# Setup loads of a hybrid encoder block: one contiguous block for the low-rank weights, smaller masks, eight slots for w_ada

### Which function is being tuned?

```python
mod = silu(c) @ w_ada + b_ada                    # D = 1024
shift, scale, gate = split(mod, 3)
h = rmsnorm(x, norm_g) * (1 + scale) + shift     # x: (16, 2048, 1024)
p = h @ w_in                                     # w_in: 1024 x 8224
q, k, v, z_gla, ra_f, ra_b, u, vs, z_gmlp, m_gla, m_gmlp = split(p)   # ra_f, ra_b: 16 columns each
log_a = max(log_sigmoid(ra @ alpha_w + alpha_b) / 16, -1.25)          # forward and backward
o = gla(q, k, v, log_a_f) + flip(gla(flip(q, k, v, log_a_b), strict)) # chunked, masked
y_gla  = (headnorm(o) * silu(z_gla)) @ w_br_gla
y_gmlp = (gelu(u) * spatial_gate(layernorm(gelu(vs))) * silu(z_gmlp)) @ w_br_gmlp
y = x + gate * ((sigmoid(m_gla) * y_gla + sigmoid(m_gmlp) * y_gmlp) @ w_out)
return rmsnorm(y, final_g)
```

### What does the change do?

- The low-rank columns come as one input of 128 x 256 float32, laid out by the host, through SyncE's queue; VectorE then copies them three times into their bf16 buffer. Before, three strided loads with a cast filled it.
- The scan mask is written by two memsets of GpSimd rather than loaded. The triangular mask is loaded for one head (128 x 128) and not four; VectorE's predicated copy in phase 2 reads it four times through a broadcast access pattern.
- w_ada has eight slots, in the buffers of Wv, Wzm, Wqk and Wst, so no load of it waits for TensorE. The first rows of x are loaded after six pieces (before: four), and the other parameters after all eight (before: four). The loads of Wv, Wzm and Wqk wait until TensorE is done with the pieces in their buffers (before: only Wqk's did).

Left out of the diff are the declarations, semaphores and host code.

```diff
--- before.py
+++ after.py
...
@@ -168,12 +169,13 @@
         lnbT = sb(top, "lnbT", [128, 8], F32)
         lorow = sb(top, "lorow", [98, 1], F32)
         i2 = sb(top, "i2", [2, 2], F32)
-        wa = [flat(w).bitcast(F32)[:, k * 2 * D:(k + 1) * 2 * D] for w in (Wst, Wqk) for k in range(2)]
+        wa = [flat(w).bitcast(F32)[:, k * 2 * D:(k + 1) * 2 * D] for w in (Wv, Wzm, Wqk, Wst) for k in range(2)]
         mod = flat(gu)[0:2, :]
         bada2 = flat(qk).bitcast(F32)[0:2, :]
         A4 = [flat(prodT).bitcast(F32)[0:98, dn * 512:(dn + 1) * 512] for dn in range(2)]
         ws32 = T[:].rearrange("p (a b) -> p a b", a=8)
-        msk32 = flat(ktok).bitcast(F32)
+        msk32 = flat(ktok).bitcast(F32)[:, 0:128]
+        ra32 = flat(vb[0]).bitcast(F32)[:, 0:256].rearrange("p (a b) -> p a b", a=8)
         ones32 = Sb[0][:].bitcast(F32)[:, 0:128]
 
         (p_ra, p_vs, p_kt, p_zf, p_zb, p_kv, p_u, p_v, p_zm, p_h, p_sg, p_q, p_k, p_gt) = sems(
...
@@ -288,18 +290,17 @@
         def sp_setup(e):
             e.dma_start(out=scT[:], in_=cT[:, :, :]).then_inc(ld_sc, 16)
             for kc in range(8):
-                if kc >= 4:
-                    e.wait_ge(wa_mm, kc - 3)
-                e.dma_start(out=wa[kc % 4], in_=w_ada[kc * 128:(kc + 1) * 128, 0:2 * D]).then_inc(wa_ld[kc % 4], 16)
-                if kc == 3:
+                e.dma_start(out=wa[kc], in_=w_ada[kc * 128:(kc + 1) * 128, 0:2 * D]).then_inc(wa_ld[kc], 16)
+                if kc == 5:
                     for k in range(2):
                         e.dma_start(out=xt[k], in_=xrows(st1(0)[1], k)).then_inc(x_ld[k], 16)
-                    e.dma_start(out=bada2, in_=b_ada[0:1, 0:2 * D].broadcast_to([2, 2 * D])).then_inc(ld_c, 16)
-                    e.dma_start(out=ngT[:], in_=ngT_d[:, :]).then_inc(ld_c, 16)
-                    e.dma_start(out=i2[:], in_=i2_d[:, :]).then_inc(ld_c, 16)
-                    for dn in range(2):
-                        e.dma_start(out=A4[dn], in_=A4_d[dn][:, :]).then_inc(ld_a4, 16)
-                    e.dma_start(out=lorow[:], in_=lo_d[:, :]).then_inc(ld_a4, 16)
+            e.dma_start(out=bada2, in_=b_ada[0:1, 0:2 * D].broadcast_to([2, 2 * D])).then_inc(ld_c, 16)
+            e.dma_start(out=ngT[:], in_=ngT_d[:, :]).then_inc(ld_c, 16)
+            e.dma_start(out=i2[:], in_=i2_d[:, :]).then_inc(ld_c, 16)
+            e.dma_start(out=ra32.rearrange("p a b -> p (a b)"), in_=w_ra[:, :]).then_inc(ld_wra, 16)
+            for dn in range(2):
+                e.dma_start(out=A4[dn], in_=A4_d[dn][:, :]).then_inc(ld_a4, 16)
+            e.dma_start(out=lorow[:], in_=lo_d[:, :]).then_inc(ld_a4, 16)
             e.dma_start(out=ws32, in_=wsT_d[:, :, :]).then_inc(b_in, 16)
             e.dma_start(out=flat(BB), in_=bs_d[0:1, :].broadcast_to([128, D])).then_inc(b_in, 16)
             e.dma_start(out=lnbT[:], in_=lnbT_d[:, :]).then_inc(b_in, 16)
...
@@ -441,12 +442,11 @@
 
         def pool_setup(e):
             e.dma_start(out=ident[:], in_=ident_d[:, :]).then_inc(ld_id, 16)
-            e.dma_start(out=mask65[:], in_=scan_d[0:1, :].broadcast_to([128, 1040])).then_inc(ld_id, 16)
-            for blk in range(3):
-                e.dma_start(out=Wra[:, :, 32 * blk:32 * blk + 32],
-                            in_=w_in_v[:, :, C_RAF:C_RAF + 32]).then_inc(ld_wra, 16)
             e.memset(RA4[96:98, :], -1.0).then_inc(g_init, 1)
             e.wait_ge(g_init, 1)
+            own_p.mark(e.memset(mask65[:], 1.0))
+            e.wait_ge(own_p.sem, own_p.n)
+            own_p.mark(e.memset(mask65[:].rearrange("p (m t) -> p m t", t=65)[:, :, 0:1], 0.0))
             for dn in range(2):
                 e.memset(flat(L[dn]), 0.0).then_inc(g_init, 1)
             e.memset(ones32, 1.0).then_inc(g_init, 1)
...
@@ -454,11 +454,15 @@
             e.memset(sel[:, 1:3], 0.0).then_inc(g_init, 1)
             e.memset(sel[:, 0:1], 1.0).then_inc(g_init, 1)
             e.memset(sel[:, 3:4], 1.0).then_inc(g_init, 1)
-            e.wait_ge(wa_ld[2], 32)
+            e.wait_ge(wa_ld[6], 16)
             for w, c0, s in ((Wvs, C_VS, ld_wvs), (Wu, C_U, ld_wu), (Wv, C_V, ld_wv), (Wzm, C_ZM, ld_wzm),
                              (Wqk, C_Q, ld_wqk)):
+                if w is Wv:
+                    e.wait_ge(wa_mm, 2)
+                if w is Wzm:
+                    e.wait_ge(wa_mm, 4)
                 if w is Wqk:
-                    e.wait_ge(wa_mm, 8)
+                    e.wait_ge(wa_mm, 6)
                     for n in range(2):
                         e.dma_start(out=w[:, :, H[n]], in_=w_in_v[:, :, c0 + n * 512:c0 + (n + 1) * 512]
                                     ).then_inc((s, ld_wk)[n], 16)
...
@@ -479,9 +483,9 @@
         def pe_setup(e):
             e.wait_ge(sc_rdy, 1)
             for kc in range(8):
-                e.wait_ge(wa_ld[kc % 4], 16 * (kc // 4 + 1))
+                e.wait_ge(wa_ld[kc], 16)
                 for n in range(4):
-                    ins = e.matmul(P[n // 2][0:2, H[n % 2]], lhsT=scT[:, kc, :], rhs=wa[kc % 4][:, n * 512:(n + 1) * 512],
+                    ins = e.matmul(P[n // 2][0:2, H[n % 2]], lhsT=scT[:, kc, :], rhs=wa[kc][:, n * 512:(n + 1) * 512],
                                    start=(kc == 0), stop=(kc == 7), skip_group_check=True)
                 ins.then_inc(wa_mm, 1)
 
...
@@ -555,14 +559,14 @@
                                        rhs=wsT[:, 4 * n + g4, :], start=True, stop=True)
                 ins.then_inc(p_sg, 1)
 
-            e.wait_ge(ld_id, 32)
+            e.wait_ge(ld_id, 16)
             trans_h(0)
             pe_mod(e)
             for s in range(NST):
                 h, q = hT[s % 2], s - 1
                 if s < NST:
                     if s == 0:
-                        e.wait_ge(ld_wra, 48)
+                        e.wait_ge(m_wra, 3)
                     else:
                         e.wait_ge(a_v, 2 * s)
                     e.wait_ge(d_h, s + 1)
...
@@ -1062,6 +1066,10 @@
                                        scalar=lorow[96:98, 0:1], in1=A4[dn][96:98, :], op0=ALU.mult,
                                        op1=ALU.subtract).then_inc(m_alpha, 1)
 
+            e.wait_ge(ld_wra, 16)
+            for blk in range(3):
+                e.tensor_copy(out=Wra[:, :, 32 * blk:32 * blk + 32], in_=ra32).then_inc(m_wra, 1)
+
         def dve_mod(e):
             e.wait_ge(ld_c, 48)
             e.wait_ge(wa_mm, 8)
...
@@ -1197,6 +1205,7 @@
                 e.tensor_tensor(out=prodT[:, n, :], in0=G[n][:], in1=gu[:, n, :], op=ALU.mult).then_inc(d_sg, 1)
 
             norm_x(0)
+            e.wait_ge(own_p.sem, 2)
             dve_mod(e)
             h_evac(0)
             for s in range(NST + 1):
...
@@ -1266,7 +1275,9 @@
         def dve_phase2(e):
             def copy_b(s, k):
                 e.wait_ge(b_A, 2 * s + k + 1)
-                e.copy_predicated(out=A[k][:], mask=mskb[:], data=P[(a, c)[k]][:, 512:1024]).then_inc(v_cp, 1)
+                e.copy_predicated(out=A[k][:].rearrange("p (m t) -> p m t", t=128),
+                                  mask=mskb[:].unsqueeze(1).broadcast_to([128, 4, 128]),
+                                  data=P[(a, c)[k]][:, 512:1024].rearrange("p (m t) -> p m t", t=128)).then_inc(v_cp, 1)
 
             def scale_T(s, k):
 
...
```

More of the change, by code:

```diff
@@ L47, in build_program @@
     w_in = din("w_in", [D, IN_W])
+    w_ra = din("w_ra", [128, 8 * 32])
     A4_d = [din("alpha4" + dn, [98, 512]) for dn in "fb"]
@@ L58, in build_program @@
     ident_d = din("c_ident", [128, 128])
-    mskb_d = din("c_maskb", [128, 512])
-    scan_d = din("c_scan", [1, 1040])
+    mskb_d = din("c_maskb", [128, 128])
     lo_d = din("c_lorow", [98, 1])
@@ L106, in build_program @@
         ident = sb(top, "ident", [128, 128], BF16)
-        mskb = sb(top, "mskb", [128, 512], I32)
+        mskb = sb(top, "mskb", [128, 128], I32)
         egf = sb(top, "egf", [128, NST, 16], F32)
@@ L126, in build_program @@
                                                   "wa_mm m_row m_t m_tr b_rs b_in b_wsb b_bb m_alpha m_msk")
-        wa_ld = [sem("wa_ld%d" % i) for i in range(4)]
+        m_wra = sem("m_wra")
+        wa_ld = [sem("wa_ld%d" % i) for i in range(8)]
         x_ld = [sem("x_ld%d" % i) for i in range(2)]
@@ L1413, in _consts @@
     t = np.arange(128)
-    scan = np.ones((1, 16, 65), np.float32)
-    scan[:, :, 0] = 0.0
     lorow = np.zeros((98, 1), np.float32)
     lorow[97] = 1.0
-    return dict(c_ident=np.eye(128, dtype=np.float32), c_scan=scan.reshape(1, 1040), c_lorow=lorow,
+    return dict(c_ident=np.eye(128, dtype=np.float32), c_lorow=lorow,
                 c_i2=np.eye(2, dtype=np.float32),
-                c_maskb=np.ascontiguousarray(np.tile((t[:, None] > t[None, :]).astype(np.float32), (1, 4))))
+                c_maskb=np.ascontiguousarray((t[:, None] > t[None, :]).astype(np.float32)))
 def make_in_maps(inp):
@@ L1438, in make_in_maps @@
         w_in=f(inp["w_in"]).reshape(D, IN_W),
```

(1 more changed line is left out.)

### Where does the old version spend its time?

The page is one execution under the profiler, slowest core; times in us unless marked ns, Lnnn a source line. Parts: engine busy times, 40 slices in busy tenths (PEclk is TensorE's granted clock), DMA queues, the critical chain, the costliest instruction groups (busy, mean ns, idle before and its releaser), DMA issues.

```text
span 1535.6 us, 29891 instructions; the slowest of 8 cores (1520.6 to 1535.6 us)
## 1 busy us (share of the span) xinstructions
PE 1447.8 (94%) x11387; PEld 1069.2 (70%) x11468; DVE 950.3 (62%) x1408; ACT 822.3 (54%) x1205; POOL 32.5 (2%) x63
## 2 busy tenths in 40 slices
PE   4668999999999999999889999999999999999997
PEld 0236777777777677777677778877788777787775
DVE  0235889889888788888724654445544456444454
ACT  1125666777777677666535444454444554445542
POOL 1100000000000000000000000000000000000000
PEclk9779999999999999999999999999999999999998
DMA  9995445655555432224972332223323133231311
GB/s 257 190 160 116 121 134 173 172 172 159 170 154 148 136 126 98 99 111 152 321 249 97 138 137 84 97 96 131 138 85 135 71 138 138 105 117 61 127 56 55
DMA packets 63853, 208.16 MB, mean 136 GB/s; under 512 B 10134, under 2 KB 12182, under 8 KB 57822
## 3 DMA queue, kind: packets, MB, share of 16 engines
q1 hardware_dynamic: 48304, 184.77, 33.8%
q0 software_dynamic: 15408, 21.47, 10.4%
HBM read 158.99 MB, written 79.18 MB: 155 GB/s over the span
## 4 chain that ended last, share of the span: by engine, by line
PE 63%; DVE 17%; DMA 7%; issue 6%; ACT 5%; another core or an unknown queue 1%; DVEq 1%; SPq 0%; ACTq 0%; POOL 0%; POOLq 0%
PE ps L667 29%; PE ps L656 14%; PE ps L531 10%; PE ps L524 3%; DMA W<-w_in 3%; DVE G L1187 3%; DMA W<-w_ada 3%; DVE hT L1171 2%; DVE T L1094 2%; DVE qk L1111 2%; DVE Cb L1121 1%; DVE Cf L1121 1%; ACT L904 1%; DMA s_sb<-Sb 1%; DVE gu L1179 1%
## 5 line engine op out<-in xcount | busy, mean ns | idle before, releaser
L531 PE MATMUL ps<-hT,W 128*128 128x256 bf16 x3072 | 351.7, 274 | 17.0 <-DMA W<-w_in 11.1
L531 PEld LDWEIGHTS ps<-hT,W 128*128 128x128 bf16 x3072 | 299.9, 98 | 66.5 <-issue 24.2
L524 PE MATMUL ps<-W,hT 128*128 128x512 bf16 x976 | 225.2, 384 | 19.5 <-DMA W<-w_in 15.4
L667 PE MATMUL ps<-hT,W 128*128 128x256 bf16 x2048 | 228.9, 273 | 2.0 <-DVE wsT L1313 1.7
L667 PEld LDWEIGHTS ps<-hT,W 128*128 128x128 bf16 x2048 | 198.4, 98 | 30.2 <-issue 7.6
L1366 DVE SCALAR_TENSOR_TENSOR qk<-qk,ps 128x1024 f32<-128x1024 f32 x32 | 39.1, 1221 | 245.7 <-PE ps L667 245.7
L524 PEld LDWEIGHTS ps<-W,hT 128*128 128x128 bf16 x1024 | 99.2, 99 | 131.2 <-issue 27.4
L656 PE MATMUL ps<-W,vb 128*128 128x512 bf16 x496 | 116.2, 379 | 0.8
L656 PE MATMUL ps<-W,hT 128*128 128x512 bf16 x495 | 113.8, 383 | 2.1 <-DVE al4b L1269 1.2
L667 PE MATMUL ps<-Cf,W 128*128 128x256 bf16 x1024 | 114.4, 273 | 0.0
L667 PEld LDWEIGHTS ps<-Cf,W 128*128 128x128 bf16 x1024 | 100.2, 98 | 11.6
(11 more groups left out here) (170 smaller groups left out, 2235.5 us busy)
## 6 DMA issues: line engine op xcount, KB each, us to landing
xt<-x SPq DMA_DIRECT2D x32, 512.0 KB, 5.0
s_qk<-qk SPq DMA_DIRECT2D x16, 1024.0 KB, 4.2
xt<-s_qk SPq DMA_DIRECT2D x16, 1024.0 KB, 4.8
W<-s_wst SPq DMA_DIRECT2D x6, 2048.0 KB, 14.8
W<-w_ada SPq DMA_DIRECT2D x8, 1024.0 KB, 20.9
W<-w_in POOLq DMA_DIRECT2D x4, 2048.0 KB, 54.2
s_hts<-hT SPq DMA_DIRECT2D x16, 512.0 KB, 2.7
s_v<-vb SPq DMA_DIRECT2D x16, 512.0 KB, 2.7
```

The lines of the kernel that those rows point to most:

```text
L524: ins = e.matmul(P[pr][:, H[n]], lhsT=h[:, kc, k * 128:(k + 1) * 128], rhs=W[:, kc, H[n]], start=(kc == 0), stop=(kc == 7))
L531: ins = e.matmul(P[pr][:, m * ST:(m + 1) * ST], lhsT=W[:, kc, c0 + m * 128:c0 + (m + 1) * 128], rhs=h[:, kc, :], start=(kc == 0), stop=(kc ...
L667: ins = e.matmul(P[pr][:, m * ST:(m + 1) * ST], lhsT=W[:, kc, c0 + m * 128:c0 + (m + 1) * 128], rhs=h[:, kc, :], start=(kc == 0), stop=(kc ...
```

### What were the times without the change?

| | before |
|---|---|
| time, median of 3 runs | 1536.17 us (1534.12 to 1750.52) |
| the profiled execution: time, span | 1537.1 us, 1535.6 us (core 2, the slowest; others from 1520.6) |
| PE busy in the span | 1447.8 us, 94% |
| DVE, ACT, POOL busy | 950.3 us, 822.3 us, 32.5 us |
| DMA packets; under 512 B | 63853; 10134 |
| PE idle ahead of L531, and ahead of L524 | 17.0 us, 19.5 us; mostly until w_in had landed (11.1 us and 15.4 us) |

### What was predicted before the run?

Transfer, with full DMA engines, was taken to bound the setup, not TensorE. From 1536 us it took off 10 us for removed DMA work, less 1 us for the new load, giving 1527 us, range 1519 to 1535.

### What happened to the run time?

Run time stayed within half a per cent, down by 0.49%.

The changed kernel takes 1528.46 us (median of 7 runs), against 1536.17 us before: a ratio of 0.9951, with a 95% interval of 0.9940 to 0.9962, or 7.5 us. Run again later beside the other kernels it gave 0.9958 [0.9943, 0.9974], 6.4 us.

A forecast was written before the change was run, and what follows sets the result against it.

The forecast's parts named there:

- The eight slots add nothing, since the engines were already full: In the setup, eight slots let w_ada stream without waiting for TensorE, but DMA engines were nearly full: no gain counted.
- 10 us less 1 us: Setup gain: 10 us, the middle of two estimates for DMA work taken away, less 1 us for the new low-rank load.
- 6 us by the rate of the first 40 us: First 40 us: 10.4 MB, 4.3 at 216 GB/s and 6.1 at 306; all at 306 takes 34 us, 6 us less.
- up to 14 us by what the cast queue had left beside five weight loads: Cast queue busy some 86 us of 130; five weight loads make up 72, leaving up to 14 for gathers and mask.
- After the last weight TensorE sets the pace, so the gain carries to the end: After the setup's last weight, TensorE sets the pace, so the whole 9 us gain reaches the end: 1527 us.
- the way to the other side: Setup: small packets cost no bandwidth, and x and alpha rows behind w_ada delay first normalization some 5 us: about 1541 us.

### Why was the prediction right, and where it was loose?

The forecast was 1527 us, 9 us less, on the ground that the DMA engines bound the setup and that small loads are taken off them. The kernel took 1528.46 us, 7.5 us less (0.9951, interval 0.9940 to 0.9962), and 6.4 us less when repeated.

**The main cause is the DMA work of the small loads, which is gone from the setup.** The 3,072 pieces of 64 bytes took 26 ns each, 5.1 us over 16 engines, and the scan mask 2.1 us. With the three gathers put back into the changed kernel, its ratio to the kernel before went from 0.9951 and 0.9958 to 0.9988, so 4.6 to 5.7 us were lost; the weight loads, which wait for w_ada, were issued at 38.8 us instead of 32.1, although w_ada comes through another queue than the gathers. In the kernel before, the contiguous low-rank block alone gave 2.8 us and the smaller masks alone 2.6 us (0.9982 and 0.9983, with intervals below 1).

**"The eight slots add nothing, since the engines were already full" held for the slots by themselves.** The slots with their new order, and nothing else, measured 1.0006 [0.9996, 1.0017]. The weight loads of w_in are issued at 32.1 us after the change and at 42.0 before, in the median of the eight cores, which looks like the slots' work. But with the slots alone they are issued at 39.9, and with all the rest but four slots at 34.1: the small loads had held them up. Whether the slots add some 2 us once the small loads are gone stays open: the median with eight is 1527.4 us, with four 1529.5, but these runs scatter too much to decide it.

**The size, 10 us less 1 us, was too large by a fifth or more.** It was the middle of two estimates, 6 us by the rate of the first 40 us and up to 14 us by what the cast queue had left beside five weight loads. The second failed: it took 72 us for the weight loads, while their packets sum to 77.8 us (61.2 for those of 2,048 bytes written and 16.6 for those of 1,024). Gathers, scan mask and three quarters of the triangular mask sum to about 8 us, less some 0.5 for the new load. The first estimate was the nearer one, but not for its reason: it had the first 20 us speed up from 216 to 306 GB/s, and they came to 245. So the middle of the two came as near as it did partly by luck. The packets' own times, some 7.5 us, give the size directly.

**"After the last weight TensorE sets the pace, so the gain carries to the end" held.** The median core is 6.4 us ahead at the second step (134.7 to 128.3) and 6.4 us ahead at the last step of phase 1 (706.3 to 699.9). The last packet of the five weight loads lands only 3.5 us earlier (124.7 to 121.2), but TensorE has work then: its last wait of over 1 us for a weight block ends at 106.7 us in the median core instead of 113.0, 6.3 earlier, and that wait sets the pace. Over the runs on one chip, 11 before and 5 of the changed kernel, the median core ends 6.6 us earlier on average and the slowest 6.3. In one profile each the last part, from the last step of phase 1 to the end, took 821.9 us before and 824.1 after; the profiles of the five kernels with parts of the change, one of them without any gain, lie from 821.8 to 825.2, so it isn't shown that the change gives anything back there.

**Of the way to the other side one half came, and cost nothing that shows.** It had the engines' share as stall on shared memory, so that small packets would cost nothing, and x and the alpha rows, now behind more of w_ada, holding back the first normalization by 5 us. The packets did cost, as above. The normalization was held back: VectorE starts it at 42.9 us in the median core instead of 36.3, and TensorE, which before did not wait for it, now waits about 5 us (4.6 to 5.7). But TensorE is done with w_ada so much earlier that its transposes of these rows still start at 44.4 us instead of 51.4, and the first projection with a weight block at 60.4 instead of 67.1, after a wait for that block.

### What carries over to other kernels?

Where the DMA engines are full, count what each packet costs, not the bytes: 0.2 MB in 64-byte pieces took as long (5.1 us) as more than 1.5 MB at the 306 GB/s of the stretch beside it. More slots for w_ada gained nothing by themselves while the engines were full (1.0006), so price the slots apart from the bytes, and look at what was put behind them: here TensorE came to wait 5 us for the first rows. And when the page shows the slowest core before and after, compare the medians of all cores, or a difference of 15 us is read where the kernel gained 7.

### What did the runs show of the hardware that was not expected?

Cores go slower in pairs that come at the same time, although no core needs another's data. When the two cores of a pair (0 and 1, 2 and 3, 4 and 5, 6 and 7) begin the last step of phase 1 within 1.3 us of each other, they need 826.5 us from there to the end; when they are over 3.5 us apart, 821.1 us (20 and 22 cores of eight profiles). A store that TensorE's work waits for takes 18.5 us to land in the first case and 14.7 in the second. The correlation of a pair's distance with its mean time is -0.92 over 32 pairs; with the cores paired in six other ways (0 with 2, 0 with 3, and so on to 0 with 7) it is between -0.49 and 0.07. The Trainium skill, "Trainium Architecture — The Big Picture", says under The hierarchy (trn2) that two NeuronCores share one HBM stack, in these very pairs; the traces agree that these pairs matter, by these 5.4 us, but no run shows that the memory is what they contend for. No kernel moved one core of a pair against the other, so this is a correlation. Work that makes all cores equally fast might cost some of its gain where all of them load at once; that it did so here is not shown.
